# The first block of a two-block model in one program section, with the row norm's reciprocal root applied after the projection

### Which function is being tuned?

```python
def first_block(x, ...):
    for l in range(DEPTH):                       # DEPTH = 2
        x = hybrid_layer(x, w_in[l], w_out[l], norm_pre[l], norm_post[l], ...)
    return x

def hybrid_layer(x, ...):
    h = rms_norm(x, g_pre)
    a_q, a_kv, a_g, b_cq, b_ckv, b_kr, c_q, c_kv, z = split_cols(h @ w_in)
    o_a = nsa_attention(a_q, a_kv, a_g, ...)
    o_b = causal_block_attention(q_full, k_full, ...)
    o_c = banded_attention(c_q, ckv, ...)
    mixed = jnp.concatenate([o_a, o_b, o_c], axis=-1) * jax.nn.silu(z)
    return x + rms_norm(mixed @ w_out, g_post)
```

### What does the change do?

The start and both layers become one program section, with the two layers written out one after the other instead of a loop. The input projection works on x times its gain; the reciprocal root is multiplied in when a result leaves PSUM, which VectorE now does. The low part of a row is one VectorE operation on x, the gain and the high part. x is loaded in four pieces with the first weight tiles between them. The bias by distance is written to HBM once for each partition and read back with a skew, so that TensorE no longer turns it. The high and low parts of the mixed rows are made during the last pairs of attention, and the first two weight tiles of the output projection are split at pairs 17 and 20. In the output projection VectorE adds all eight rows of x, and the results stay in PSUM for six of eight tiles.

```diff
-            a.activation(kit.xrstd[:], kit.xsum[:], ACT.Ln, bias=kit.eps[:, 0:1], scale=1.0 / D).then_inc(s["ln_made"], 1)
...
-                v.scalar_tensor_tensor(hn[:, c, :], kit.x[:, c, :], kit.gpre[:, c:c + 1], kit.xrstd[:],
-                                       ALU.mult, ALU.mult).then_inc(s["hn_made"], 1)
...
-                g.tensor_tensor(kit.xl[:, c, :], hn[:, c, :], kit.xh[:, c, :].bitcast(F32), ALU.subtract
-                                ).then_inc(s["xlo_made"], 1)
...
+        for i in range(4):
+            sp.dma_start(kit.x[:, 2 * i:2 * i + 2, :], d["x"][:, 2 * i:2 * i + 2, :]).then_inc(s[f"x_in{i}"], 16)
+            if i < 2:
+                fetch_first(sp, st, i)
...
+def low_part_of_row(v, kit, s, l, c):
+
+    v.wait_ge(s["xhi_made"], c + 1)
+    v.scalar_tensor_tensor(kit.xl[:, c, :], kit.x[:, c, :], kit.gains[:, 0, l, c:c + 1], kit.xh[:, c, :].bitcast(F32),
+                           ALU.mult, ALU.subtract).then_inc(s["xlo_made"], 1)
...
+            gain = kit.gains[:, 0, l, c:c + 1]
+            a.activation(kit.xh[:, c, :], kit.x[:, c, :], ACT.Copy, scale=gain).then_inc(s["xhi_made"], 1)
+            a.activation(xsq[:, c, :], kit.x[:, c, :], ACT.Square).then_inc(s["xsq_made"], 1)
...
+                out = v.tensor_tensor(proj[:, i, :], src, kit.xrstd[:], ALU.mult)
...
+        if l == 0:
+            for i in range(HL_RING):
+                split(i)
+            for c in range(DC):
+                low_part_of_row(v, kit, s, 0, c)
+        for i in range(N_IN):
+            if i < N_IN - HL_RING:
+                split(i + HL_RING)
+            if i == 1:
+                if l == 0:
+                    begin["mask_rows"](v)
+                for c in range(1, DC):
...
+                    v.tensor_tensor(xsq[:, 0, :], xsq[:, 0, :], xsq[:, c, :], ALU.add).then_inc(s["xsq_added"], 1)
...
+        convert_at = {NU - 4: (0, 1), NU - 3: (2, 3), NU - 2: (4, 5), NU - 1: (6,)}
...
+        for p in range(DC):
+            g.wait_ge(s["turned"], groups_of[NU - L_RING // 2 + p // 2][-1] + 1)
+            g.wait_ge(o["xhi_made"], p + 1)
+            g.tensor_tensor(kit.xl[:, p, :], rows_of(p), kit.xh[:, p, :].bitcast(F32), ALU.subtract
+                            ).then_inc(o["xlo_made"], 1)
...
+            v.scalar_tensor_tensor(row, row, kit.gains[:, 1, l, c:c + 1], rs[:], ALU.mult, ALU.mult
+                                   ).then_inc(s["scaled"], 1)
+            v.wait_ge(s["scaled"], c + 1)
+            v.tensor_tensor(kit.x[:, c, :], row, kit.x[:, c, :], ALU.add).then_inc(s["x_made"], 1)
+            if more and c:
+                low_part_of_row(v, kit, first.s[l + 1], l + 1, c - 1)
```

More of the change, by code:

```diff
@@ new lines, with rows_arriving, high, low @@
+OUT1_SEMS = ("xhi_made", "xlo_made", "y_kept", "sq_made", "sqsum_made", "sq_summed", "ln_made", "rstd_made", "scaled",
+             "x_made")
+def rows_arriving(pe, st, n, banks, order, xh, xl, wait_hi, wait_lo):
+    def high(u, k):
+        three_products(pe, st, banks[u], u, order[k], xh, xl, k, k == 0, False, low=False)
+    def low(u, k):
+        mm = three_products(pe, st, banks[u], u, order[k], xh, xl, k, False, k == DC - 1, low=True)
+        if k == DC - 1:
+            mm.then_inc(st.mm_done, 1)
+    together = DC - 2
+    pe.wait_ge(st.w_split, n + 1 + RAW_RING)
+    for k in range(together):
+        wait_hi(k)
+        high(0, k)
+        if k == 0:
+            pe.wait_ge(st.w_split, n + 2 + RAW_RING)
+        high(1, k)
+        if k:
+            wait_lo(k - 1)
+            low(0, k - 1)
+            low(1, k - 1)
+    for u in range(2):
+        for k in range(together, DC):
+            wait_hi(k)
+            high(u, k)
+            wait_lo(k - 1)
+            low(u, k - 1)
+        wait_lo(DC - 1)
+        low(u, DC - 1)
@@ new lines, in weight_tile @@
+def weight_tile(pe, st, n, out, order, xh, xl):
+    slot = n % HL_RING
+    pe.wait_ge(st.hi_made, n + 1)
+    for k in range(DC):
+        w = order[k]
+        pe.matmul(out[:], st.hi[:, slot, w * P:(w + 1) * P], xh[:, k, :], start=k == 0, stop=False)
+    pe.wait_ge(st.w_split, n + 1 + RAW_RING)
+    for k in range(DC):
+        w = order[k]
+        pe.matmul(out[:], st.lo[:, slot, w * P:(w + 1) * P], xh[:, k, :], start=False, stop=False)
+    for k in range(DC):
+        w = order[k]
+        mm = pe.matmul(out[:], st.hi[:, slot, w * P:(w + 1) * P], xl[:, k, :], start=False, stop=k == DC - 1)
+    mm.then_inc(st.mm_done, 1)
@@ new lines, with __init__, sb @@
+class First:
+    def __init__(self, kit, ctx):
+        self.kit, nc = kit, kit.nc
+        def sb(name, shape, dt=F32, c=ctx):
+            t = c.enter_context(nc.sbuf_tensor(name, shape, dt))
+            rest = -math.prod(shape[1:]) % LINE // 8 * 8
+            if rest:
+                c.enter_context(nc.sbuf_tensor(f"{name}_rest", [P, rest], F32))
+            return t
+        with ExitStack() as early:
+            self.w1 = sb("w1", [P, CMP_LEN * P], c=early)
+        self.pt_ring = sb("pt_ring", [P, PT_RING, 2, T])
+        kit.stream.allocate_parts(ctx)
+        with ExitStack() as early:
+            self.vec = sb("vec", [A_HEADS, 2 * T], c=early)
+            self.near = sb("near", [C_HEADS, NEAR_W], c=early)
+            self.hot = sb("hot", [BKT, 2 * T], c=early)
+            self.msk = sb("msk", [A_HEADS, 2 * T], c=early)
+            self.msk_near = sb("msk_near", [C_HEADS, NEAR_W], c=early)
+            self.rel = sb("rel", [BKT, A_HEADS + C_HEADS], c=early)
+        with ExitStack() as early:
+            self.y = sb("y1", [P, Y_KEPT, T], c=early)
+            self.ysq = sb("sq3", [P, 2, T], c=early)
+            self.acc = sb("acc3", [P, T], c=early)
+            self.lnv = sb("lnv3", [P, T], c=early)
+            self.rs = sb("rs3", [P, T], c=early)
+        self.qf = sb("qf", [96, B_HEADS, T])
+        self.kf = sb("kf", [96, B_HEADS, T])
+        self.cv = sb("cv", [P, NT, HD])
+        self.mv = sb("mv", [P, NT, B_HEADS * HD])
+        self.kc = sb("kc", [P, NCMP])
+        self.vc = sb("vc", [NCMP, P])
+        self.gate = sb("gate", [P, NT, 12])
+        self.nsink = sb("nsink", [P, C_HEADS])
+        n = len(attention_pairs())
+        self.negm = sb("negm", [P, n, 2])
+        self.tot = sb("tot", [P, n, 2])
+        self.inv = sb("inv", [P, n, 2])
+        self.hid = sb("hid", [P, 2, 32])
+        self.eh = sb("eh", [P, 2, 32])
+        self.ge = sb("ge", [P, NT, 12])
+        self.start = kit.sems("start", ("gains_in", "x_in0", "x_in1", "x_in2", "x_in3", "loaded", "vec_mm", "vec_made",
+                                        "stored", "read_a", "read_c", "set"))
+        self.s = [kit.sems(f"first{l}", FIRST_SEMS) for l in range(DEPTH)]
+        self.o = [kit.sems(f"out{l}", OUT1_SEMS) for l in range(DEPTH)]
@@ new lines, in attend, with here @@
+    out_bank = {t: (4, 7)[i % 2] for i, t in enumerate(TILES)}
+    def here(j):
+        return (j,) if 0 <= j < NU else ()
+    xsq = proj[:, DC:2 * DC, :]
+    sq = proj[:, C_CKV + 2:C_CKV + 5, :]
+    rq = (proj[:, C_QA + 1, :], proj[:, C_QA, :])
+    rot_k = proj[64:96, C_KSLC:C_KWIN + 1, :]
+    rot_q = proj[64:96, C_KR:C_CMP + 1:C_CMP - C_KR, :]
+    tpe = proj[:, C_KSLC:C_KWIN + 1, :].rearrange("p b (h i) -> p b h i", h=2)
+    vr = proj[:, C_V, :].rearrange("p (n c) -> p n c", c=P)
+    ident = k1[:, K_ID:K_ID + P]
@@ new lines, in attend, with lg, pt, values @@
+    cos, sin = k1[64:96, K_TRIG:K_TRIG + T], k1[96:128, K_TRIG:K_TRIG + T]
+    assert C_KWIN == C_KSLC + 1 and C_CKV + 4 == C_QA and C_QA + 1 < C_KSLC and XSUM_BANK == 3
+    def lg(i):
+        return kit.lg_ring[:, i % L_RING]
+    def pt(i):
+        return pt_ring[:, i % PT_RING]
+    def values(u, hh, j):
+        if u["kind"] == "cmp":
+            return vc[:, 0:HD]
+        if u["kind"] == "mla":
+            h = u["heads"][hh]
+            return mv[:, j, h * HD:(h + 1) * HD]
+        if u["kind"] == "swa":
+            return cv[:, j, :]
+        return vr[:, j, 0:HD] if u["kind"] == "slc" else vr[:, j, HD:2 * HD]
@@ new lines, in bias, with wait_copies @@
+    def bias(u, hh):
+        h = u["heads"][hh]
+        if u["kind"] == "cmp":
+            at = 415 - P * u["n"]
+            return kit.biasA[:, h, at:at + CMP_STRIDE * (NCMP - 1) + 1:CMP_STRIDE]
+        if u["kind"] == "mla":
+            return k1[:, K_CAUSAL + T - u["width"]:K_CAUSAL + T]
+        if u["kind"] == "swa":
+            return kit.biasC[:, h, 256 - u["width"]:256]
+        return kit.biasA[:, h, T - u["width"]:T]
+    def wait_copies(eng, g):
+        if n_v[g]:
+            eng.wait_ge(s["pt_by_v"], n_v[g])
+        if n_a[g]:
+            eng.wait_ge(s["pt_by_a"], n_a[g])
@@ new lines, in scale_probabilities, with group_shape @@
+    def scale_probabilities(eng, i, hh):
+        u = pairs[i]
+        row = lg(i)[:, hh, 0:u["width"]]
+        if "branch" in u:
+            b = u["heads"][hh] * 3 + u["branch"]
```

(294 more changed lines are left out.)

948 lines of the change are left out of this document (328 added, 620 removed).

### Where does the old version spend its time?

One profiled execution on the slowest core, in us unless ns is written; L12 is line 12 of the kernel. 1 busy time (PEld: TensorE's weight loads), 2 busy tenths in 40 slices (PEclk: granted clock), 3 DMA queues, 4 the chain that ended last, 5 costly groups with the idle time before them and its releaser, 6 DMA issues. The chain is left out here.

```text
span 2657.4 us, 35733 instructions
## 1 busy us (share of the span) xinstructions
PE 2513.5 (95%) x13328; PEld 2002.8 (75%) x13328; DVE 1274.9 (48%) x1879; ACT 685.4 (26%) x1365; POOL 673.9 (25%) x516
## 2 busy tenths in 40 slices
PE   7999879998799999999899999899999999999997
PEld 4875558765488888787688888688887887788886
DVE  4446454465443334586733344433344876533344
ACT  2126431165221110354311110311100642311101
POOL 1006430064233321200433311233311101433311
PEclk9999989998899999998999999899999999999999
DMA  5310123200322332230233332233322321233322
GB/s 205 95 56 1 41 94 98 69 1 17 102 87 95 99 111 91 72 97 25 87 100 98 95 113 89 64 95 97 112 99 72 96 65 56 83 99 95 116 98 75
DMA packets 57556, 223.35 MB, mean 84 GB/s; under 512 B 6696, under 2 KB 7848, under 8 KB 57056
## 3 DMA queue, kind: packets, MB, share of 16 engines
q1 hardware_dynamic: 56000, 213.97, 25.0%
q10 hardware_dynamic: 1440, 7.79, 0.8%
HBM read 219.59 MB, written 2.15 MB: 83 GB/s over the span
## 5 line engine op out<-in xcount | busy, mean ns | idle before, releaser
L171 DVE CAST two_hi<-two_raw 128x1024 fp32r<-128x1024 f32 (+1 forms) x292 | 219.8, 753 | 907.6 <-PE bank L240 897.1
L233 PE MATMUL bank<-xh,two_hi 128*128 128x512 f32 x1728 | 429.8, 391 | 0.1
L240 PE MATMUL bank<-xl,two_hi 128*128 128x512 f32 x1728 | 427.5, 389 | 0.0
L236 PE MATMUL bank<-xh,two_lo 128*128 128x512 f32 x1728 | 426.8, 389 | 0.0
L173 DVE TENSOR_TENSOR two_lo<-two_raw,two_hi 128x1024 fp32r<-128x1024 f32 (+1 forms) x292 | 400.9, 1373 | 10.0
L236 PEld LDWEIGHTS bank<-xh,two_lo 128*128 128x128 f32 x1728 | 324.4, 188 | 67.6
L240 PEld LDWEIGHTS bank<-xl,two_hi 128*128 128x128 f32 x1728 | 324.4, 188 | 67.2
L233 PEld LDWEIGHTS bank<-xh,two_hi 128*128 128x128 f32 x1728 | 322.9, 188 | 68.6 <-issue 1.4
L1464 POOL TENSOR_TENSOR up_hm<-up_sg,up_hm 128x512 f32<-128x512 f32 x88 | 197.5, 2244 | 555.9 <-ACT up_hm L1446 555.9
L233 PE MATMUL bank<-hh,two_hi 128*128 128x512 f32 x704 | 171.8, 392 | 0.0
L240 PE MATMUL bank<-hl,two_hi 128*128 128x512 f32 x704 | 171.4, 390 | 0.0
(11 more groups left out here) (318 smaller groups left out, 3131.9 us busy)
## 6 DMA issues: line engine op xcount, KB each, us to landing
two_raw<-in_up SPq DMA_DIRECT2D x180, 512.0 KB, 3.5
two_raw<-in_down SPq DMA_DIRECT2D x64, 704.0 KB, 4.0
one_raw<-in_w_in SPq DMA_DIRECT2D x52, 512.0 KB, 3.6
two_raw<-in_w_in SPq DMA_DIRECT2D x40, 512.0 KB, 3.6
one_raw<-in_w_out SPq DMA_DIRECT2D x16, 512.0 KB, 3.5
two_raw<-in_w_out SPq DMA_DIRECT2D x16, 512.0 KB, 3.7
w<-in_w ACTq DMA_DIRECT2D x2, 2048.0 KB, 10.5
x<-in_x SPq DMA_DIRECT2D x1, 2048.0 KB, 8.3
```

The lines of the kernel that those rows point to most:

```text
L171: v.tensor_copy(st.hi[:, h, 0:w], st.raw[:, r, 0:w]).then_inc(st.hi_made, 1)
L233: pe.matmul(out[:], st.hi[:, slot, k * P:(k + 1) * P], xh[:, h * kp + k, :], start=h == 0 and k == 0, stop=False)
L236: pe.matmul(out[:], st.lo[:, slot, k * P:(k + 1) * P], xh[:, h * kp + k, :], start=False, stop=False)
L240: mm = pe.matmul(out[:], st.hi[:, slot, k * P:(k + 1) * P], xl[:, h * kp + k, :], start=False, stop=h == pieces - 1 and k == kp - 1)
```

### What were the times without the change?

| what | value |
|---|---|
| time, median of 3 | 2661.77 us |
| the profiled execution: its time; its span | 2659.23 us; 2657.4 us |
| TensorE busy | 2513.5 us, 95% of the span |
| VectorE, ScalarE, GpSimd busy | 1274.9, 685.4, 673.9 us |
| one weight tile split (second block): VectorE cast, then subtraction | 753 ns and 1373 ns |
| one row's low part by GpSimd (output projection, first layer) | 1572 ns |
| granted TensorE clock over the span | 0.971 |
| TensorE busy in 400 to 480 us (input projection, second layer) | 10.00 us of each 10 us |

### What happened to the run time?

Slower: a run takes 0.89% more time than it did.

The changed kernel takes 2688.61 us (median of five runs, 2685.05 to 2691.57) against 2661.77 us before. Over all runs of both kernels the ratio is 1.0089, with a 95% interval of 1.0074 to 1.0104: slower by 0.9% (the two medians alone give 1.0101). The profiled execution took 2689.47 us, its span is 2687.7 us, and its mean granted clock 0.959 against 0.971.

The account below looks back on a forecast made before the run. The prediction took TensorE to bound the kernel, working 95% of the span, with gains only in its gaps. Its terms, 27 + 10 + 12 - 5 = 44 us, gave 2618 us, range 2602 to 2636.

Parts of the forecast that it names:

- distance rows, a sum of squares, splits and evictions: Costs the change adds: the first two give back about 4 us at the start, the others some 5 us in all.
- The strongest way to the other side: Each layer's dense stretch: VectorE's evictions, splits and sums of squares stall TensorE 2 us a tile, about 2675 us; slower: 0.02.
- part of 10 - 5: Both layers: 10 us gained entering the output projections, less some 5 us for splits within attention and evictions on VectorE.
- from there to the second block's first product: End of the second layer: VectorE makes all additions and the useless squares go; about 0.
- The start: First projection, begun at 41.02 us before: its first two tiles end near 23 us instead of about 54; gain about 27 us.
- the entries of the output projections: Where output projections begin: high parts and weight splits are ready, GpSimd's low parts start earlier; 5 us a layer, 10 in all.
- two splits within attention and 24 evictions on VectorE: Work added within attention and on VectorE, counted against the gains; some 5 us in all.
- The stretch between the layers: Between layers: second reduction and normalising go, each row costs VectorE 3.4 us, 27 us for eight; gain about 12 us.

### Why was the prediction wrong?

The main cause: the change replicates the bias by distance 128 times as it writes it to HBM, 2048 KB from four partitions and 1536 KB from eight, on the queue that also loads the weight tiles. That store takes some 114 us (28.5 to 143.0), the tiles behind it come late (the first one 80.6 us after its issue began), and TensorE waits 83.5 us. With the same copies made from HBM to HBM, partition first, on the same queue, the kernel took 2604.33 us, 84 us less than the changed kernel and 0.978 of the kernel before. With the store unaltered on ScalarE's queue it took 2606.62 us, and with one copy in place of 128 it took 2604.85 us.

The failed step. The prediction listed what the change adds as distance rows, a sum of squares, splits and evictions, some 9 us in all, and gave the store of the replicated bias no term: it was put at nothing, without a reason. The size could be worked out from the change (4 x 128 x 1024 and 8 x 128 x 384 elements of four bytes, 3.7 MB), and the changed code showed the source of 4 and 8 partitions and the store's place in the sync engine's list of weight loads. Adding the volume alone would not have been enough: at the 292 GB/s of the start it is 12.6 us, which the tiles loaded ahead cover, as the HBM copies showed. What counts is that the large store keeps only four of the 16 DMA engines busy and that each 4 KB packet takes 0.614 us: 512 packets on four engines are 128 x 0.614 = 79 us, before the small store is counted. The runs did not separate the two factors, engines and time per packet; the HBM copies changed both. By an estimate from the same numbers it took both: 16 engines at 0.614 us would need 32 x 0.614 = 20 us, and four engines at the weight loads' 0.18 us 128 x 0.18 = 23 us. Why a packet of this store takes so long stays open.

The Trainium skill's page "DMA: Bandwidth & Descriptors" ("Why a DMA increments its semaphore by 16 and not by 1") states that a transfer is spread over the largest number up to 16 that divides the slowest dimension of both sides; for a slowest dimension of four that is four engines, and by that rule the trace agrees (a share of 24.1% with four source partitions, 93 to 96% with 128 outermost, weight tiles among them). The same page ("Queues, rings and completion order") states that a DMA engine takes turns between the queues it has work for, packet by packet; with the store on ScalarE's queue the trace has both queues moving data in the same stretch (45 to 140 us: 26.0% and 25.9% of the engines' time) and weight tiles that land in 17.0 us (median), which fits; the turns of one engine are not shown by any run here.

The strongest way to the other side was named wrongly too: a VectorE that stalls TensorE by 2 us a tile, to 2675 us. (The figure does not come out either: 2 us on the 48 tiles of two layers are 96 us, which on top of 2618 are 2714.) VectorE did take on the evictions, yet with the copies made from HBM TensorE worked 10.00 of each 10 us from 40 to 60 us, and 80.00 us of 360 to 440 us in the second layer. So the slower time came by another road.

The other terms are read from the profiled executions of the kernel before and of the one with HBM copies, which differ by 53.7 us, by the moments at which a stage's third weight tile starts on TensorE.

| stretch | predicted gain, us | measured gain, us |
|---|---|---|
| start to the third tile of the first layer (55.7, now 29.2) | 27 | 26.5 |
| from there to the third output tile, first layer (320.8, now 295.6) | part of 10 - 5 | -1.3 |
| from there to the third tile of the second layer (395.0, now 351.8) | 12 | 18.0 |
| from there to the third output tile, second layer (662.6, now 616.6) | part of 10 - 5 | 2.8 |
| from there to the second block's first product (727.0, now 676.9) | 0 | 4.1 |
| the second block, untouched | 0 | 3.6 |

The start came out at its size, in part by luck. The prediction let eight low parts on VectorE, at 1.39 us each, pace the first two weight tiles and had these end at 23 us. With the HBM copies the low parts took 0.75 us each, and from 11.6 us on TensorE paced itself: its products took 0.63 us each until about 17 us and 0.39 us after that, and the two tiles ended at 24.9 us. The distance rows behind them took 4.4 us, close to the 4 us counted for them and the sum of squares.

For the entries of the output projections, where GpSimd's low parts start earlier, the prediction counted 5 us a layer, and against them 5 us in all for two splits within attention and 24 evictions on VectorE; the two together gave 1.5 us in place of 5. Split at the first output product (304.0 and 646.3 us before, 282.7 and 603.9 now), the entries gave 3.9 and 3.6 us, and the input projections with attention cost 5.2 and 0.8 us. Both terms were right in kind, the gain a quarter too large.

The stretch between the layers gave half as much again as predicted. A row costs VectorE 0.75 + 0.69 + 0.74 = 2.2 us, not the 3.4 that the prediction counted: the prices taken from the kernel before, 1388 and 1259 ns, are means over operations beside a busy GpSimd and others at 0.75 and 0.69 us. Eight rows are 9.6 us less by that, which covers the 6 us of difference; that VectorE paces the stretch is read from its 8.65 and 8.74 us of work in 330 to 340 and 340 to 350 us, and was not tested. The prediction also read that TensorE idled for most of 350 to 383 us in the kernel before. It worked 18.5 of these 33 us, for its rows leave out 360 to 370 us, in which it worked 8.74 us at a clock of 0.66.

The 3.6 us of the second block come mostly from one wait of TensorE for a high part, 11.7 us in the kernel before and 7.4 us with the HBM copies; why it shrank stays open. The sum predicted, 44 us, was 12 us too small without the slow store (56.3 us between 2660.65 and 2604.33), a time still inside the stated range; the store's 84 us turned the sign.

### What carries over to other kernels?

Price every transfer that a change adds, by its shape as well as its bytes: here a store from four partitions kept four of 16 DMA engines busy, and the weight tiles behind it in its queue waited for it. Put a long transfer that nobody needs soon on another queue than the stream that TensorE lives on, where the engine that issues it can afford to be held (ScalarE was, for 27.72 us), or replicate from HBM with the partitions outermost. A window in which all engines are idle and the DMA is at a quarter is the sign to look for.

### What did the hardware show that was not expected?

A DMA queue can hold up its issuing engine: with the large store in it, issuing the small one took 34.36 us on the sync engine's queue and 27.72 us on ScalarE's, and issuing the four weight loads behind the two stores took 68.03 us, where an issue at the start of the kernel takes about 0.4 us.

VectorE's operations on two operands in SBUF (the memory that the engines read from) were slower beside GpSimd. In the kernel before, the first three of eight normalised rows, begun before GpSimd's first subtraction at 41.0 us, took 746 ns each, and the median of the eight, which run on beside these subtractions, was 1771 ns. The same kind of operation, making the low part, with GpSimd idle took 741 to 752 ns in all 16 cases of the kernel with HBM copies (shortest, median and longest in ns, then first and last start in us):

```profile
L764 DVE SCALAR_TENSOR_TENSOR proj<-x,gpre,xrstd x8: 746/1771/1779, 39.5 to 48.2; 128x512 f32<-128x512 f32 x8
L588 DVE SCALAR_TENSOR_TENSOR xl<-x,gains,xh x16: 741/746/752, 11.5 to 347.6; 128x512 fp32r<-128x512 f32 x16
```

The Trainium skill's page "SBUF — State Buffer" ("SBUF: two separate sides") states that an operation of VectorE with two inputs in SBUF and one of GpSimd that reads SBUF exclude each other for the whole instruction; the trace fits it, and with such a rule the prediction's prices of a low part and an addition would have been 0.75 and 0.69 us.

With TensorE idle, its granted clock fell to 0.50 (1.2 of 2.4 GHz) and was there when work came back: the first eight products after the 83.5 us took 3.75 us, the same eight in full work 1.98 us.
